# Seven raw buffers instead of three for the first twenty weight pieces of a hybrid encoder layer

## Chip, cores and metric

The kernel runs on 1 core of one Trainium2 chip. The metric is the device time of one execution in microseconds (us). TensorE is PE in the profile, its weight load PEld, VectorE DVE, ScalarE ACT, GpSimd POOL and SyncE, which issues most transfers, SP.

## What is computed

One encoder layer on 1024 tokens of width 1024 in float32, with 256 memory tokens. A mixer (gated linear attention and spatial gating, joined in an output projection), cross-attention into the memory, and a SwiGLU network, each with an RMS norm before and after:

```python
xn = rmsnorm(x, norm_mix_pre)
h = xn @ w_in                                   # q, k, v, g, gate rank, u, sv
mix = concatenate([gla_mixer(...), spatial_gating_mixer(...)], axis=-1) @ w_out
x = x + rmsnorm(mix, norm_mix_post)
xa = memory_cross_attention(rmsnorm(x, norm_x_pre), rmsnorm(mem, norm_mem), w_xq, w_xkv, w_xo)
x = x + rmsnorm(xa, norm_x_post)
f = swiglu_ffn(rmsnorm(x, norm_ffn_pre), w_ffn_gu, w_ffn_down)
return x + rmsnorm(f, norm_ffn_post)
```

In the cross-attention `kv = memn @ w_xkv`, the scores are `q · k` per head and the output goes through `w_xo`. The kernel first multiplies the memory's keys with `w_xq` and its values with `w_xo`, once for 256 memory tokens ("score weights" and "output weights"), and keeps both products in DRAM for later.

## The kernel before

**Products in three parts.** Every float32 product is made of three passes: each operand is split into a high part (a copy rounded to the fast float32 format) and a low part (the rest), and `three` (lines 1581 to 1586) adds high x high, high x low and low x high. For a weight, ScalarE writes the high part (`w_hi`, `splits_hi`, lines 503 and 505) and VectorE then the low part (`w_lo`, `splits_lo`, lines 512 and 514), after which it counts `lo_split`.

**Pieces and chunks.** The weights of all projections come in 19 chunks of 512 columns (`CHUNKS`, line 77), each in four pieces of 512 KB, numbered p = 0 to 75. Chunks 0 to 4 are keys 0, query weights 0, keys 1, query weights 1, values 0 (xk0, xq0, xk1, xq1, xv0), so pieces 0 to 19. A piece lands in a raw buffer of 4 KB per partition and is split from there into one of two chunk slots. There are three raw buffers (`raw`, line 248): piece p uses buffer p mod 3, and SP issues it once piece p-3 has its low part (`piece`, line 538). Chunk c+1 is split while chunk c is multiplied; `SPLIT_AT` (lines 179 to 191) says at which step.

**Steps.** TensorE works through a list `STEPS`: xk0 is steps 0 to 3, xq0 4 to 11, xk1 12 to 15, xq1 16 to 23, xv0 24 to 27, xv1 28 to 31, then the output weights (xo). An xk or xv step is 24 products, an xq step 12. Results of xk and xv steps are copied by ScalarE as high part (`kv_hi`, line 885) and split by VectorE (`kv_lo`, line 1226). The first xq step needs `kv_lo` of the last xk step. Results of xq steps go through ScalarE into nine staging buffers, three of them (`stage_a`, line 265) in the memory of `act_lo`, and GpSimd stores them to DRAM (line 743).

**Token tiles.** The input's eight tiles x0 to x7 (128 tokens each) pass in the same stretch through two buffers `tok`, which first hold the two memory tiles. For each: SP loads it (`x_in`, line 559) when the tile two before has been transposed; ScalarE squares and sums it (line 831); GpSimd makes the rms factor (lines 732, 735); VectorE scales it (line 1151); TensorE transposes it (line 1609); ScalarE evacuates it into `act_hi` (line 871) and VectorE into `act_lo` (line 1197). Tile t fills columns 128t to 128t+127 of `act_hi`, so tiles 4 to 7 fill columns 512 to 1023. These tables set the order by hand: tile t is transposed at steps 12, 14, 16, 18, 24, 25, 27, 29 (`X_TR`), squared at steps 7, 9, 13, 15, 18, 21, 25, 26 (`X_SQUARE`), and loaded just ahead of pieces 4, 5, 15, 16, 18, 19, 23, 24 (`X_BEFORE`).

**Order on an engine.** Each engine runs its list in program order and stops at its first unfinished wait. At step n ScalarE does: for an xk or xv result of step n-1 the copy `kv_hi` first, then the evacuation of a tile transposed at n, else the evacuation first and the copy of step n-1 after it; then the splits due at n, then the square due at n (lines 1043 to 1068). VectorE runs in the same manner (lines 1458 on), with the scaling of a tile behind the split. At tile x4 the evacuation also waits for the stores out of `stage_a` (line 867).

Of the kernel before, what the change touches and what calls it, by code (L numbers as in the profile page):

```python
# [27 lines left out]
F32 = mybir.dt.float32  # L28
# [5 lines left out]
P = 128  # L34
# [11 lines left out]
def build(nc, x, mem, norm_mix_pre, w_in, w_gate_up, b_gate, gla_onorm, sg_ln_g, sg_ln_b,  # L46
          w_spatial, b_spatial, w_out, norm_mix_post, norm_x_pre, norm_mem, w_xq, w_xkv,
          w_xo, norm_x_post, norm_ffn_pre, w_ffn_gu, w_ffn_down, norm_ffn_post, out):
    _, T, D = x.shape
    NM = mem.shape[1]  # L50
    KT, TT, MT = D // P, T // P, NM // P
    CW = 512
# [14 lines left out]
    w_in, w_xqT, w_xkv, w_xo, w_out = w_in[0], w_xq[0], w_xkv[0], w_xo[0], w_out[0]  # L67
# [14 lines left out]
           "v": (w_in, OFF_V), "g": (w_in, OFF_G), "sv": (w_in, OFF_SV), "u": (w_in, OFF_U),  # L82
           "wo": (w_out, 0), "s": (s_dram, 0), "o": (o_dram, 0)}
    NPIECE = 4 * len(CHUNKS)
    NRAW = 3

    def splits(p):
        return p + 1
# [16 lines left out]
    i = FT - 1  # L105
# [74 lines left out]
    for c, (name, b) in enumerate(CHUNKS):  # L180
        if c == 0:
            continue
        at = {("xk", 1): [("xq", 0, j) for j in (1, 2, 4, 5)],
              ("xv", 0): [("xq", 1, j) for j in (1, 2, 4, 5)]}.get((name, b))
        if (name, b) == ("o", 1):
            at = [("o", 0, j) for j in range(4)]
        if at is None:
            f, n = FIRST[c - 1], LAST[c - 1] - FIRST[c - 1] + 1
            at = [STEPS[f + (j * n) // 4] for j in range(4)]
# [22 lines left out]
    def stage_uses(no, m):  # L212
        return sum(stage_no(q) == no for q in range(m))
# [5 lines left out]
    with ctx:  # L219
# [3 lines left out]
        at = {}  # L223
# [8 lines left out]
        def place(name, shape, dt, offset):  # L232
            return nc.alloc_sbuf_tensor_at(name, shape, dt, offset=offset)
# [10 lines left out]
        act_hi = place("act_hi", [P, KT, T], F32R, at["act_hi"])  # L244
        act_lo = place("act_lo", [P, KT, T], F32R, at["act_lo"])
        w_hi = place("w_hi", [P, 2, KT, CW], F32R, at["w_hi"])
        w_lo = place("w_lo", [P, 2, KT, CW], F32R, at["w_lo"])
        raw = place("raw", [P, NRAW, 2 * CW], F32, at["raw"])

        resid = place("resid", [P, TT, D], F32, at["resid"])  # L250
        kv_hi = place("kv_hi", [P, 2 * KT, NM], F32R, at["resid"])
# [132 lines left out]
        def sem(name):  # L384
            return ctx.enter_context(nc.semaphore(name))


        raw_landed = [sem(f"raw_landed{i}") for i in range(NRAW)]
        gu_landed = [[sem(f"gu_landed{i}{h}") for h in range(2)] for i in range(2)]
        small_landed, part_landed = sem("small_landed"), sem("part_landed")  # L390
        rows_landed, rows_landed_pool, gains_landed = (sem("rows_landed"), sem("rows_landed_pool"),
# [7 lines left out]
        hi_split, lo_split = sem("hi_split"), sem("lo_split")  # L399
# [69 lines left out]
        def tr_target(g, b, hi):  # L469
            kind, i = g  # L470
            if kind == "mem":
                w = memT_hi if hi else memT_lo
                return w[:, 4 * b:4 * b + 4, i * P:(i + 1) * P]
            w = act_hi if hi else act_lo
            return w[:, 4 * b:4 * b + 4, i * P:(i + 1) * P]

        def tr_bank(g, b):
            return ps[:, TR + 2 * TR_PAIR[TRNO[g]] + b, :].rearrange("p (a n) -> p a n", a=4)


        def piece_gain(p):
            name, _ = CHUNKS[p // 4]
            if name in ("xk", "xv"):
                return pre["mem"]
            if name in ("qk", "v", "g", "sv", "u"):
                return pre["mix"]
            if name == "wo":
                return pre["gla"] if p % 4 < 2 else None
            return pre["x"] if name == "s" else None

        def split_parts(p):
            g = piece_gain(p)
            c, j = divmod(p, 4)
            r = raw[:, p % NRAW, :].rearrange("p (k n) -> p k n", k=2)
            if g is None:
                return [(None, r, lambda w: w[:, c % 2, 2 * j:2 * j + 2, :])]
            return [(g[:, 2 * j + k:2 * j + k + 1], r[:, k, :],
                     (lambda k: lambda w: w[:, c % 2, 2 * j + k, :])(k)) for k in range(2)]
# [17 lines left out]
            last.then_inc(lo_split, 1)  # L516

        def landed(eng, p):
            eng.wait_ge(raw_landed[p % NRAW], 16 * (p // NRAW + 1))

        def slot_free(eng, p):
            if p // 4 >= 2:
# [11 lines left out]
        def _(sp):  # L534
# [1 line left out]
            xd = x[0].rearrange("(t p) d -> t p d", p=P)  # L536

            def piece(p):
                if p >= NRAW:
                    q = p - NRAW  # L540
                    sp.wait_ge(lo_split, splits(q))
                (name, b), j = CHUNKS[p // 4], p % 4
                if name == "xq":

                    sp.dma_start(raw[:, p % NRAW, :],
                                 w_xqT[(4 * b + j) * P:(4 * b + j + 1) * P, :]).then_inc(raw_landed[p % NRAW], 16)
                    return
                w, off = SRC[name]
                if name in ("s", "o") and j == 0 and b == 0:
                    for no in range(9):  # L550
                        n = stage_uses(no, 16 if name == "s" else 32)
                        if n:
                            sp.wait_ge(stored[no], 16 * n)
                src = w[2 * j * P:(2 * j + 2) * P, off + b * CW:off + (b + 1) * CW]
                sp.dma_start(raw[:, p % NRAW, :].rearrange("p (k n) -> p k n", k=2),
                             src.rearrange("(k p) n -> p k n", p=P)).then_inc(raw_landed[p % NRAW], 16)


            def x_in(t):
# [5 lines left out]
            for p in range(NPIECE):  # L565
# [18 lines left out]
                c, j = divmod(p, 4)  # L584
# [225 lines left out]
        def _(act):  # L810
# [32 lines left out]
            def tr_evac(g):  # L843
                n = TRNO[g]
                act.wait_ge(tr_done, n + 1)
                if g[0] == "ws":
                    nc.scalar.activation(wsT[:, :, :].rearrange("p a b -> p (a b)"), ps[:, TR + 2 * TR_PAIR[n], :],
                                         ACT.Copy).then_inc(tr_hi, 2)
                    return
                if g[0] == "xn3":  # L850
                    t = g[1]
                    b0 = TR + 2 * TR_PAIR[n]
                    both = ps[:, b0:b0 + 2, :].rearrange("p b (a n) -> p (b a) n", a=4)
                    cols = slice(t * P, (t + 1) * P)
                    if t < 4:

                        act.wait_ge(x_back[t], 32)
                        nc.scalar.activation(resid[:, t, :].rearrange("p (a n) -> p a n", a=8), both,
                                             ACT.Copy).then_inc(x_raw, 1)
                        nc.scalar.activation(act_hi[:, :, cols], both, ACT.Copy).then_inc(tr_hi, 2)  # L860
                    else:
                        act.wait_ge(x_back[t], 32)
                        nc.scalar.activation(resid[:, t, 0:CW].rearrange("p (a n) -> p a n", a=4), both[:, 0:4, :],
                                             ACT.Copy).then_inc(tr_hi, 1)
                        nc.scalar.activation(act_hi[:, 4:8, cols], both[:, 4:8, :], ACT.Copy).then_inc(tr_hi, 1)
                    return
                if g == ("x", 4):
                    for no in range(3, 6):
                        act.wait_ge(stored[no], 16 * stage_uses(no, 16))
                for b in range(2):  # L870
                    nc.scalar.activation(tr_target(g, b, True), tr_bank(g, b), ACT.Copy).then_inc(tr_hi, 1)

            def split(p):
                if p == 0:
                    act.wait_ge(columns_ready, 1)
                landed(act, p)
                slot_free(act, p)
                splits_hi(act, split_parts(p))
# [157 lines left out]
            in_square(("mem", 1))  # L1036
            split(0)
            tr_evac(("mem", 0))
            split(1)
            tr_evac(("mem", 1))  # L1040
            split(2)
            split(3)
# [54 lines left out]
            for m in range(PAIRS):  # L1097
# [3 lines left out]
                if m + 4 in POS and pair_in_ring(m + 4):  # L1101
                    n = POS[m + 4]
# [3 lines left out]
            for t in range(TT):  # L1106
                h, j = divmod(t, 4)
# [17 lines left out]
        def _(dve):  # L1125
# [74 lines left out]
            def split(p):  # L1200
                dve.wait_ge(hi_split, splits(p))
                splits_lo(dve, split_parts(p))
# [676 lines left out]
```

## Time and profile before

| | us |
|---|---|
| median of 3 runs | 1327.23 |
| lowest and highest run | 1327.18, 1332.33 |
| the profiled execution, its own time | 1333.67 |
| span of the profiled execution | 1331.8 |
| TensorE busy in it | 1288.9 (97%) |
| mean granted TensorE clock in it | 0.991 of full |

All durations and moments below are from the one profiled execution, counted from the start of its span. Its own time is 1.9 us more than its span and 6.4 us more than the median of the runs. "Idle before" in a row is how long the engine had stood when the instruction began, and "<-" names what released it.

### The profile page before, as it was taken

The page shows a single profiled execution, that of the slowest core. Times are in us where ns is not written, and L with a number is a line of the kernel's source. Part 1 is how long each engine was busy: PE and PEld are TensorE (multiplying, and loading weights), DVE is VectorE, ACT ScalarE, POOL GpSimd, SP SyncE. Part 2 cuts the span into 40 slices and gives each one's busy share as a digit, 9 for nine tenths or more (in the row PEclk, how much of TensorE's full clock was granted, in tenths as well). Part 3 has the DMA queues.
Part 4 walks back from the last instruction along what each step waited for, and adds up shares of the span by engine and source line. Part 5 has one row for each costly group of instructions (what it writes and reads, how often), then busy time and mean ns, then how long its engine had stood idle before and what let it go on. Part 6 is the DMA issues. An engine that isn't in the chain of part 4 may idle for free.

```text
span 1331.8 us, 17044 instructions
## 1 busy us (share of the span) xinstructions
PE 1288.9 (97%) x6409; PEld 1081.5 (81%) x6409; DVE 741.3 (56%) x1111; ACT 543.1 (41%) x1022; POOL 216.1 (16%) x340
## 2 busy tenths in 40 slices
PE   6889999999999999999998999999999999999996
PEld 5888798778888888888876888888888888888885
DVE  4564341336443474454688667666766666655645
ACT  5776142342132363344454333333333334445431
POOL 1222000111000120002110000001555445000012
PEclk9999999999999999999998999999999999999998
DMA  6778221111123111112123555554444457797723
GB/s 235 243 233 266 95 64 48 33 32 48 64 95 111 48 48 44 52 49 95 48 80 144 188 185 214 190 185 177 172 174 166 151 187 246 258 364 233 229 87 118
DMA packets 75777, 189.71 MB, mean 142 GB/s; under 512 B 9456, under 2 KB 10032, under 8 KB 75696
## 3 DMA queue, kind: packets, MB, share of 16 engines
q1 hardware_dynamic: 64128, 151.35, 34.1%
q0 software_dynamic: 11520, 37.27, 7.5%
q8 instruction: 51, 0.84, 0.3%
q14 instruction: 30, 0.25, 0.1%
q10 hardware_dynamic: 48, 0.01, 0.0%
HBM read 137.22 MB, written 51.38 MB: 142 GB/s over the span
## 4 chain that ended last, share of the span: by engine, by line
PE 88%; DVE 3%; DMA 3%; ACT 2%; issue 2%; POOL 1%; DVEq 0%; SPq 0%; ACTq 0%; POOLq 0%
PE ps L1584 28%; PE ps L1586 28%; PE ps L1585 28%; PE ps L1609 2%; DMA tok<-in_x 1%; DVE w_lo L514 1%; DMA wraw<-in_w_ffn_gu 1%; ACT ps L831 1%; PE ps L1683 1%; POOL rstd L735 0%; DMA wsT<-in_b_spatial 0%; ACT w_hi L505 0%; PE ps L1657 0%; DMA raw<-in_w_xkv 0%; DMA score_weights<-stage_a 0%
## 5 line engine op out<-in xcount | busy, mean ns | idle before, releaser
L1584 PE MATMUL ps<-w_hi,act_hi 128*128 128x512 f32 (+1 forms) x704 | 273.4, 388 | 0.0
L1586 PE MATMUL ps<-w_hi,act_lo 128*128 128x512 f32 (+1 forms) x704 | 267.7, 380 | 0.0
L1585 PE MATMUL ps<-w_lo,act_hi 128*128 128x512 f32 (+1 forms) x704 | 267.4, 380 | 0.0
L1586 PEld LDWEIGHTS ps<-w_hi,act_lo 128*128 128x128 f32 x704 | 132.4, 188 | 25.5
L1584 PEld LDWEIGHTS ps<-w_hi,act_hi 128*128 128x128 f32 x704 | 132.5, 188 | 25.2 <-issue 1.5
L1585 PEld LDWEIGHTS ps<-w_lo,act_hi 128*128 128x128 f32 x704 | 132.6, 188 | 23.7
L1585 PE MATMUL ps<-act_lo,w_hi 128*128 128x512 f32 x384 | 149.4, 389 | 0.0
L1358 DVE TENSOR_TENSOR w_lo<-wraw,w_hi 128x512 fp32r<-128x512 f32 x132 | 99.4, 756 | 85.9 <-ACT w_hi L967 85.9
L1584 PE MATMUL ps<-sums_hi,w_hi 128*128 128x512 f32 x352 | 138.4, 393 | 5.0 <-ACT ffn L1019 2.6
L1586 PE MATMUL ps<-sums_hi,w_lo 128*128 128x512 f32 x352 | 138.3, 393 | 0.0
L967 ACT ACTIVATE w_hi<-wraw 128x512 fp32r<-128x512 f32 x132 | 82.6, 628 | 88.2 <-PE ps L1586 75.9
L1584 PE MATMUL ps<-act_hi,w_hi 128*128 128x512 f32 x296 | 115.4, 390 | 0.0
L1586 PE MATMUL ps<-act_hi,w_lo 128*128 128x512 f32 x296 | 115.2, 389 | 0.0
L1364 DVE TENSOR_TENSOR w_lo<-wraw,w_hi 128x1024 fp32r<-128x1024 f32 x53 | 70.6, 1334 | 58.7 <-ACT w_hi L978 58.4
L1584 PE MATMUL ps<-w_hi 128*128 128x512 f32 x264 | 102.7, 389 | 0.0
L1585 PE MATMUL ps<-w_lo,w_hi 128*128 128x512 f32 x264 | 102.7, 389 | 0.0
L1586 PE MATMUL ps<-w_hi,w_lo 128*128 128x512 f32 x264 | 102.7, 389 | 0.0
L514 DVE SCALAR_TENSOR_TENSOR w_lo<-raw,columns,w_hi 128x512 fp32r<-128x512 f32 x96 | 67.6, 748 | 54.6 <-ACT w_hi L505 54.5
L978 ACT ACTIVATE w_hi<-wraw 128x1024 fp32r<-128x1024 f32 x53 | 56.2, 1061 | 70.8 <-PE ps L1586 53.8
L1585 PEld LDWEIGHTS ps<-act_lo,w_hi 128*128 128x128 f32 x384 | 72.1, 188 | 14.9
L1584 PEld LDWEIGHTS ps<-sums_hi,w_hi 128*128 128x128 f32 x352 | 66.6, 189 | 20.4 <-issue 6.5
L1586 PEld LDWEIGHTS ps<-sums_hi,w_lo 128*128 128x128 f32 x352 | 66.9, 190 | 14.0
(242 smaller groups left out, 2199.4 us busy)
## 6 DMA issues: line engine op xcount, KB each, us to landing
wraw<-in_w_ffn_gu SPq DMA_DIRECT2D x44, 512.0 KB, 4.4
hidden_a<-ffn POOLq DMA_DIRECT2D x44, 256.0 KB, 3.4
hidden_s<-ffn POOLq DMA_DIRECT2D x44, 256.0 KB, 2.4
raw<-in_w_in SPq DMA_DIRECT2D x20, 512.0 KB, 3.6
wraw<-hidden_s SPq DMA_DIRECT2D x35, 256.0 KB, 3.5
raw<-in_w_xkv SPq DMA_DIRECT2D x16, 512.0 KB, 5.3
wraw<-down_sums SPq DMA_DIRECT2D x31, 256.0 KB, 4.7
wraw<-in_w_ffn_down SPq DMA_DIRECT2D x27, 256.0 KB, 4.0
```

What stands on the lines that cost most here:

```text
L514: last = nc.vector.scalar_tensor_tensor(out=dst(w_lo), in0=r, scalar=g, in1=h, op0=ALU.mult, op1=ALU.subtract)
L831: ins = nc.scalar.activation(junk[:, 0:w], p_, ACT.Square, scale=sc, accum_out=ss[:, s % 2, i:i + 1])
L967: nc.scalar.activation(w_hi[:, 1, n % RING, :], b_of(kind, i), ACT.Copy).then_inc(ring_hi, 1)
L978: nc.scalar.activation(pair_at(m, True), pairs[n % 4], ACT.Copy).then_inc(ring_hi, 2)
L1358: nc.vector.tensor_tensor(w_lo[:, 1, n % RING, :], b_of(kind, i), w_hi[:, 1, n % RING, :].bitcast(F32), ALU.subtract).then_inc(ring_lo, 1)
L1364: nc.vector.tensor_tensor(pair_at(m, False), pairs[n % 4], pair_at(m, True).bitcast(F32), ALU.subtract).then_inc(ring_lo, 2)
L1584: nc.tensor.matmul(out_, lh, rh, start=first, stop=False, skip_group_check=onto)
L1585: nc.tensor.matmul(out_, lh, rl, start=False, stop=False, skip_group_check=onto)
L1586: return nc.tensor.matmul(out_, ll, rh, start=False, stop=last, skip_group_check=onto)
L1609: ins = nc.tensor.transpose(ps[:, bank_, (j % 4) * P:(j % 4 + 1) * P], s, ident[:, :])
L1683: ins = nc.tensor.matmul(sg_psum(t, h), wsT[:, h, :], half[:, t, h * P:(h + 1) * P], start=True, stop=True)
```

## The change

For the first twenty pieces there are seven raw buffers: the three of before, and four more (`raw_act`) in columns 512 to 1023 of `act_hi`, which tiles x4 to x7 fill later. Piece p < 20 uses buffer p mod 7 and waits for piece p-7; piece 20 on uses buffer (p-20) mod 3 and waits for the last piece before it in that buffer (20, 21 and 22 for 14, 15 and 16, then p-3). Each buffer has its own semaphore. The query weight pieces, whose 4 KB rows went to one contiguous run, are now written as two runs of 2 KB. ScalarE waits for the low part of piece 19 before it evacuates x4.

```diff
--- before.py
+++ after.py
@@ -82,7 +82,18 @@
            "v": (w_in, OFF_V), "g": (w_in, OFF_G), "sv": (w_in, OFF_SV), "u": (w_in, OFF_U),
            "wo": (w_out, 0), "s": (s_dram, 0), "o": (o_dram, 0)}
     NPIECE = 4 * len(CHUNKS)
-    NRAW = 3
+
+
+    NRAW, NRAW_DEEP, DEEP = 3, 7, 20
+
+    def raw_no(p):
+        return p % NRAW_DEEP if p < DEEP else (p - DEEP) % NRAW
+
+    def raw_uses(p):
+        return sum(raw_no(q) == raw_no(p) for q in range(p))
+
+    def raw_before(p):
+        return max((q for q in range(p) if raw_no(q) == raw_no(p)), default=None)
 
     def splits(p):
         return p + 1
@@ -245,7 +256,13 @@
         act_lo = place("act_lo", [P, KT, T], F32R, at["act_lo"])
         w_hi = place("w_hi", [P, 2, KT, CW], F32R, at["w_hi"])
         w_lo = place("w_lo", [P, 2, KT, CW], F32R, at["w_lo"])
-        raw = place("raw", [P, NRAW, 2 * CW], F32, at["raw"])
+        raw = place("raw", [P, NRAW, 2, CW], F32, at["raw"])
+        raw_act = place("raw_act", [P, KT, T], F32, at["act_hi"])
+
+        def raw_buf(p):
+            no = raw_no(p)
+            return raw[:, no, :, :] if no < NRAW else raw_act[:, 2 * (no - NRAW):2 * (no - NRAW) + 2, CW:T]
+
 
         resid = place("resid", [P, TT, D], F32, at["resid"])
         kv_hi = place("kv_hi", [P, 2 * KT, NM], F32R, at["resid"])
@@ -385,7 +402,7 @@
             return ctx.enter_context(nc.semaphore(name))
 
 
-        raw_landed = [sem(f"raw_landed{i}") for i in range(NRAW)]
+        raw_landed = [sem(f"raw_landed{i}") for i in range(NRAW_DEEP)]
         gu_landed = [[sem(f"gu_landed{i}{h}") for h in range(2)] for i in range(2)]
         small_landed, part_landed = sem("small_landed"), sem("part_landed")
         rows_landed, rows_landed_pool, gains_landed = (sem("rows_landed"), sem("rows_landed_pool"),
@@ -491,7 +508,7 @@
         def split_parts(p):
             g = piece_gain(p)
             c, j = divmod(p, 4)
-            r = raw[:, p % NRAW, :].rearrange("p (k n) -> p k n", k=2)
+            r = raw_buf(p)
             if g is None:
                 return [(None, r, lambda w: w[:, c % 2, 2 * j:2 * j + 2, :])]
             return [(g[:, 2 * j + k:2 * j + k + 1], r[:, k, :],
@@ -516,7 +533,7 @@
             last.then_inc(lo_split, 1)
 
         def landed(eng, p):
-            eng.wait_ge(raw_landed[p % NRAW], 16 * (p // NRAW + 1))
+            eng.wait_ge(raw_landed[raw_no(p)], 16 * (raw_uses(p) + 1))
 
         def slot_free(eng, p):
             if p // 4 >= 2:
@@ -536,14 +553,13 @@
             xd = x[0].rearrange("(t p) d -> t p d", p=P)
 
             def piece(p):
-                if p >= NRAW:
-                    q = p - NRAW
-                    sp.wait_ge(lo_split, splits(q))
+                if raw_before(p) is not None:
+                    sp.wait_ge(lo_split, splits(raw_before(p)))
                 (name, b), j = CHUNKS[p // 4], p % 4
                 if name == "xq":
 
-                    sp.dma_start(raw[:, p % NRAW, :],
-                                 w_xqT[(4 * b + j) * P:(4 * b + j + 1) * P, :]).then_inc(raw_landed[p % NRAW], 16)
+                    sp.dma_start(raw_buf(p), w_xqT[(4 * b + j) * P:(4 * b + j + 1) * P, :].rearrange(
+                        "p (k n) -> p k n", k=2)).then_inc(raw_landed[raw_no(p)], 16)
                     return
                 w, off = SRC[name]
                 if name in ("s", "o") and j == 0 and b == 0:
@@ -552,8 +568,7 @@
                         if n:
                             sp.wait_ge(stored[no], 16 * n)
                 src = w[2 * j * P:(2 * j + 2) * P, off + b * CW:off + (b + 1) * CW]
-                sp.dma_start(raw[:, p % NRAW, :].rearrange("p (k n) -> p k n", k=2),
-                             src.rearrange("(k p) n -> p k n", p=P)).then_inc(raw_landed[p % NRAW], 16)
+                sp.dma_start(raw_buf(p), src.rearrange("(k p) n -> p k n", p=P)).then_inc(raw_landed[raw_no(p)], 16)
 
 
             def x_in(t):
@@ -865,6 +880,7 @@
                         nc.scalar.activation(act_hi[:, 4:8, cols], both[:, 4:8, :], ACT.Copy).then_inc(tr_hi, 1)
                     return
                 if g == ("x", 4):
+                    act.wait_ge(lo_split, splits(DEEP - 1))
                     for no in range(3, 6):
                         act.wait_ge(stored[no], 16 * stage_uses(no, 16))
                 for b in range(2):
```

## Rows read from the trace of the kernel before

**Rows 1.** page, part 1: busy time, share of the span, instructions by engine

```profile
PE 1288.9 (97%) x6409; PEld 1081.5 (81%) x6409; DVE 741.3 (56%) x1111; ACT 543.1 (41%) x1022; POOL 216.1 (16%) x340
```

**Rows 2.** busy us per 10 us, PE to POOL; clock, DMA share, GB/s

```profile
60.00:70.00 10.00, 7.92 (x54) 7.95 (x55) 4.99 (x9) 4.59 (x9) 1.89 (x4) 0.83 0.66 214
...
90.00:100.00 10.00, 7.40 (x52) 7.20 (x51) 5.64 (x10) 5.62 (x12) 0.86 (x2) 0.86 0.38 129
...
120.00:130.00 10.00, 10.00 (x48) 8.29 (x47) 4.84 (x7) 8.25 (x15) 3.46 (x7) 1.00 0.98 340
```

**Rows 3.** timeline of PE: start, us, instruction, idle time before it

```profile
31.60 0.36 PE L1584 MATMUL ps<-kv_hi,w_hi 128*128 128x256 f32 x1 [1.02 <-DVE kv_lo L1226]
...
44.87 0.39 PE L1584 MATMUL ps<-memT_hi,w_hi 128*128 128x256 f32 x1 [0.65 <-ACT stage_a L893]
...
62.08 0.36 PE L1584 MATMUL ps<-kv_hi,w_hi 128*128 128x256 f32 x1 [3.69 <-DVE kv_lo L1226]
...
97.33 0.58 PE L1584 MATMUL ps<-memT_hi,w_hi 128*128 128x256 f32 x1 [2.60 <-DVE w_lo L514]
```

**Rows 4.** chain that ended last, in order of time: start, us, what

```profile
2.09 6.22 DMA wsT<-in_b_spatial
...
36.59 4.86 DMA raw<-in_w_xkv
...
44.67 7.88 DMA tok<-in_x
...
74.87 4.82 DMA score_weights<-stage_a
...
84.48 6.54 DMA tok<-in_x
```

**Rows 5.** timeline of ACT: split 11, square of x2, kv_hi, square of x7

```profile
41.48 1.34 ACT L505 ACTIVATE w_hi<-raw,columns 128x512 fp32r<-128x512 f32 x2 [0.47 <-DMA raw<-in_w_xkv]
...
52.57 0.60 ACT L831 ACTIVATE ps<-tok 128x512 f32<-128x512 f32 x1 [3.20 <-DMA tok<-in_x]
...
59.01 0.38 ACT L885 ACTIVATE kv_hi<-ps 128x256 fp32r<-128x256 f32 x1
...
91.04 0.60 ACT L831 ACTIVATE ps<-tok 128x512 f32<-128x512 f32 x1 [2.98 <-DMA tok<-in_x]
```

**Rows 6.** timeline of DVE: scaling of x2 and of x3, then kv_lo

```profile
55.13 0.75 DVE L1151 TENSOR_SCALAR tok<-tok,rstd 128x1024 f32<-128x1024 f32 x1 [4.50 <-POOL rstd L735]
...
60.85 0.75 DVE L1151 TENSOR_SCALAR tok<-tok,rstd 128x1024 f32<-128x1024 f32 x1 [0.84 <-POOL rstd L735]
61.52 0.42 DVE L1226 TENSOR_TENSOR kv_lo<-ps,kv_hi 128x256 fp32r<-128x256 f32 x1
```

**Rows 7.** timeline of PE: transposes of x0, x1, x2, x3 and the steps behind

```profile
43.18 1.03 PE L1609 MATMUL ps<-ident,tok 128*128 128x128 f32 x8
...
50.72 1.03 PE L1609 MATMUL ps<-ident,tok 128*128 128x128 f32 x8
51.51 0.36 PE L1584 MATMUL ps<-memT_hi,w_hi 128*128 128x256 f32 x1
...
57.35 1.04 PE L1609 MATMUL ps<-ident,tok 128*128 128x128 f32 x8
...
66.47 1.09 PE L1609 MATMUL ps<-ident,tok 128*128 128x128 f32 x8
...
100.33 0.53 PE L1584 MATMUL ps<-memT_hi,w_hi 128*128 128x256 f32 x1
```

**Rows 8.** transfer of piece 2, issued at 2.7 us

```profile
DMA to landing us min/median/max: 8.0/8.0/8.0
```

**Rows 9.** transfer of tile x1, issued at 17.7 us behind piece 4

```profile
DMA to landing us min/median/max: 4.6/4.6/4.6
```

**Rows 10.** transfer of tile x5, issued at 67.6 us

```profile
DMA to landing us min/median/max: 3.8/3.8/3.8
```

**Rows 11.** score store issued by POOL at 47.1 us

```profile
DMA to landing us min/median/max: 8.4/8.4/8.4
```

## The prediction, made before the changed kernel was run

> **What bounds the kernel now.** I read the page first: TensorE is busy for 1288.9 us, 97% of the span [rows 1], so an edit pays only where TensorE stands still or is slow. The table by stage says where that is: from 120 us on TensorE is busy all of each 10 us and at full clock, while 60 to 70 us shows 7.92 us busy at a granted clock of 0.83 and 90 to 100 us shows 7.40 at 0.86 [rows 2]: full clock is 2.4 GHz, and these are mixtures with stretches at 1.2 GHz. So the change, which touches only weight pieces 0 to 19 and what they delay, works in the first 110 us and can give back only what is lost there. TensorE's own timeline splits the loss into stops [rows 3]: 1.02 us at 31.6 and 0.65 us at 44.9, then the two large ones, 3.69 us before 62.08 and 2.60 us before 97.33. The chain that ended last tells what is behind them [rows 4]: token tile x2 in transfer for 7.88 us from 44.67, and token tile x7 for 6.54 us from 84.48. The stops at 31.6 and at 110 us have no transfer behind them: the last projection of a chunk must be copied and split (kv_hi on ScalarE, kv_lo on VectorE) before the next chunk may start. Deeper weight buffers do nothing for them.
>
> How a late x2 stops TensorE must be read in program order. ScalarE waits 3.20 us for x2 and squares it at 52.57 [rows 5]. Behind it in ScalarE's order stand the copy of step 13, the evacuation of x1, splits 14 and 15 and the square of x3; only then comes kv_hi of step 15, at 59.01 [rows 5], though TensorE had finished step 15 by 57.35, when it began the transposes of x2 [rows 7]. VectorE too has the scaling of x3 (60.85) ahead of kv_lo (61.52) [rows 6]. TensorE starts step 16 at 62.08 [rows 3]. The late x7 does the same: its square at 91.04 after a wait of 2.98 us [rows 5] stands ahead of split 23, for which step 28 waits until 97.33.
>
> **The change, part by part.**
>
> (1) Order on the SP queue. Piece 3 goes out with pieces 0 to 2 instead of after the split of piece 0. Pieces 4, 5 and 6 wait for no split any more, but x0 and x1 still stand ahead of 4 and 5, and both need the transposes of the memory tokens: they go out from about 12 us. Piece p then waits for the split of p-7 instead of p-3. By 30.5 us pieces up to 14 are issued (14 waits for split 7); before, piece 14 went out at 44.29, just ahead of x2. Bytes and packets stay; only the times move. Each issue keeps its 0.33 to 0.38 us on SP, which nobody waits for. ScalarE and VectorE read a strided source of the same size, taken at 0 because the forms are elementwise.
>
> (2) The early piece 3. Its risk is the start: the gain vectors (6.22 us from 2.09) are on the chain [rows 4]. They land at 8.3 us, while piece 2, issued beside them at 2.7 us, takes 8.0 us and lands at 10.7 [rows 8]. A piece that is issued behind it adds to the end of the queue, not in front of the vectors: 0. The bound above is one piece's transfer time, 0.5 MB at the 400 GB/s of a full slice, 1.3 us. The Trainium skill (DMA: Bandwidth & Descriptors, Queues, rings and completion order) says that each DMA engine goes round robin between queues packet by packet, so a deeper SP queue would not push back another queue's small transfer; that the vectors landed ahead of piece 2 agrees.
>
> (3) Pieces 4 to 7. ScalarE waited for pieces 4 and 5, but TensorE then worked at chunk 0 from piece 0 to 3 and step 4 waits for kv_lo of step 3 alone: 0 saved, and the 1.02 us at 31.6 stays.
>
> (4) Piece 11. It was issued at 36.59 and took 4.86 us [rows 4]; ScalarE waited 0.47 us for it at 41.48 [rows 5], and TensorE's step 12 at 44.87 waited for a ScalarE copy that stands behind it [rows 3]. With the piece there, step 12 starts at 44.4: 0.47 us.
>
> (5) x2 and x3. x2 still waits for the transposes of x0, which begin at 43.18 and take 1.0 us [rows 7], so it goes out at 44.25. But pieces 12 to 14 are no longer ahead of it. Its latency: 7.88 us now; with only score stores beside it, piece 11 took 4.86 [rows 4]; x5 with nothing beside it 3.8, x1 behind one piece 4.6 [rows 9, 10]. I take 4.9, since the stores of 45 to 47 us stay: x2 lands at 49.15 instead of 52.55. Then the same instructions that ran from 52.57 to 59.01 on ScalarE, each as long as then: square 49.2 to 50.7, copy of step 13 to 51.05, evacuation of x1 to 52.4, split 14 to 53.4, copy of step 14 (TensorE ends it at 54.0) to 54.4, split 15 to 55.4. x3 goes out at 51.35 with nothing ahead (before, piece 15 was), 3.8 us, lands at 55.15: square 55.4 to 56.9. TensorE ends step 15 at 56.9, so kv_hi is no longer late. What is late next is VectorE: the scaling of a token tile ran 1.1 us behind its square for x2 (55.13, the square ended at 54.06) and 1.9 us for x3, while a VectorE split lay beside GpSimd's part [rows 6]; no split lies there now, so the scaling of x3 runs 58.0 to 58.7, kv_lo to 59.1, and step 16 starts at 59.2 instead of 62.08: **2.9 us**, (4) included. Bounds: with x2 still at 7.88 us the whole order stays, and 0.5 us is saved.
>
> (6) The clock behind it. From 62.08 to 66.47 two steps take 4.39 us [rows 3, 7]; eight such steps took 11.58 us from 31.60 to 43.18 [rows 3, 7], so two are 2.90. The 1.5 us are the clock's low level after the long stop. After (5) TensorE stands from 57.9 (x2's transposes done) to 59.2, 1.3 us; a stop of 1.02 us at 31.6 left the clock at full, one of 2.60 did not. 1.3 is nearer the first: **1.5 us** saved (bounds 0 and 1.5).
>
> (7) 63 to 84 us. ScalarE is full here, so its order simply moves 4.4 us forward. Two things could stop it. The evacuation of x4 has a new wait, for the split of piece 19, ahead of an old one for the score stores in the same memory. Queued behind it on ScalarE are the copy of step 23 and split 20, and TensorE waits for those. Split 19 is done before the last of these stores is even 3 us old, and that store lands at 79.7 (74.87 plus 4.82) [rows 4]: the new wait costs 0. The store itself meets a new crowd: x5 now leads pieces 19 to 22, issued one after the other from 63.2 us, 2.6 MB or some 7 us of transfer, until about 71, and the store goes out at 70.5. Nearly out: I keep 4.8 us. Bounds: 3.8 as the lone x5, and 8.4 as a store that was issued at 47.1 amid five transfers [rows 10, 11].
>
> (8) x7. It stands behind piece 23, which waits for the split of piece 20, since from piece 20 on there are three buffers again: SP issues x7 at 84.48 [rows 4] right behind it, now at 80.1. But x6 and pieces 20 to 22, which filled the engines, landed long ago. Like x1 behind one piece, 4.6 us [rows 9] instead of 6.54: 84.7. ScalarE, free at 83.6, squares it then; split 23 and step 28 follow 6.3 us later (91.04 to 97.33) [rows 3, 5], at 91.0: 6.3 us early in all, **1.9 us** more. TensorE reaches that point at 90.3, so it stops 0.7 us instead of 2.60.
>
> (9) The clock behind that. The last 6 products of step 28 and the transposes of x7 take 3.00 us (97.33 to 100.33). At full clock two steps of 24 products take 5.85 (44.87 to 50.72), so 6 take 0.73, and a tile's transposes 0.79 (50.72 to 51.51) [rows 3, 7]: **1.5 us** saved.
>
> From 100 us on TensorE sets the pace and what follows it moves along. Sum: 2.9 + 1.5 + 1.9 + 1.5 = 7.8 us. The profiled execution (1333.67 us, 1.9 us outside its span) would have a span of 1324.0; the median of the runs is 6.4 us under that execution, and I carry the difference over whole: 1327.23 - 7.8 = 1319.4 us.
>
> A page's figure, in a sentence by itself: the Trainium skill (DMA: Bandwidth & Descriptors, Anatomy of one DMA) fits a transfer as 2.0 us plus its bytes at 436 GB/s, 3.2 us for 0.5 MB; with x2, x3 and x7 at that estimate the sum would be some 2 us larger, but this trace's lone x5 took 3.8.
>
> **Rivals.**
> *Only the first half comes.* x7 still takes 6.5 us, as its issue alone took 0.8 us in this trace, and the second stop and its slow stretch remain: 4.4 us, 1322.8. For it: x7 keeps its place behind a weight piece. Against: x1 in the same place took 4.6 [rows 9].
> *Token tiles stay late.* x2 shares the DMA engines with the score stores and the piece that now follows it, and takes its 7.88 us as before; the stop before step 16, the slow clock behind it and x7's latency stay: 0.5 us, 1326.7. For it: the store of 47.1 took 8.4 us [rows 11], beside x2. Against: piece 11, with stores beside it, took 4.86 [rows 4].
> *The crowd moves to the store (slower).* The burst x5, 19 to 22 holds the last score store at 8.4 us instead of 4.8: 3.6 us on ScalarE at x4's evacuation, and a stop of over 2.6 us for TensorE with its 1.5 us of slow clock. This decides from the point where the store is later than the gain of the first half; with only the 0.5 us of (4) saved it is +4.6 us, 1331.8. The rule of round robin in (2) bears on this as well: shared packet by packet the store would lose up to half its rate, which would cost it an estimated 0.7 us (0.25 MB at half of 400 GB/s), not 3.6.
> *The buffers do not fill.* If the token tiles in the SP order were what holds the pieces back, nothing would change: 1327.2. That holds for pieces 15, 16, 18 and 19, but 7 to 14 are free of it.
>
> **How the numbers follow.** Forecast 0.55; first half only 0.22; token tiles late 0.12; store slower 0.06; no effect 0.05. 0.5% of the time, about what a measurement of this kernel can tell from no change, is 6.6 us, or 1320.6: my forecast lies 1.2 us beyond. The forecast's own spread is 1317.5 (stores 1.3 us faster, x3 alone at 3.5) to 1321.5. Of its 0.55 some 0.07 ends above 1320.6, and the first rival can end below it where only one slow stretch stays (0.05): faster 0.53. Over 0.5% slower, above 1333.9, is only the far half of the third rival, with a late start on top (1.3 us, the bound of (2)) and a longer slow stretch: 0.03; that leaves 0.44 within 0.5%. The range goes past the first rival towards the second, whose ends are where the rest lies: 1317.5 to 1325.5.
>
> **What would show it.** Right: SP issues pieces 4 to 6 by 14 us and piece 14 near 30; x2 takes 5 us or less and x3 4; step 16 starts near 59 and the clock stays full behind it; ScalarE's wait for x7 is near 1 us, the stop before step 28 below 1 us; both stretches that showed 0.83 and 0.86 are near 1.0; from 110 us on everything stands 7 to 8 us earlier. Wrong: the first product later than 16.06; x2 over 6 us; a wait for the store above 2 us at x4's evacuation; a low clock after a stop of 1.3 us.

## The result: 0.29% faster, half of what was forecast

The changed kernel takes 1326.18 us (median of 20 runs, 1325.11 to 1327.23); the kernel before, in 20 runs beside it, 1329.76 us (1327.18 to 1334.22). The ratio is 0.9971, 95% interval 0.9965 to 0.9978: 3.9 us less by the ratio and 3.6 by the medians, where 7.8 us less was forecast. The forecast of 1319.4 us is missed by 6.8 us. Of these, 2.5 us lie in where it started: it was subtracted from 1327.23 us, the median of three runs, and twenty runs gave 1329.76. The rest is the gain. The profiled execution of the changed kernel has a span of 1323.5 us, 8.3 us under the profiled one of before, and was forecast at 1324.0. So the forecast fits the two profiles and misses the runs, and the question is how the profile of before stands to its other executions.

**The profile after.** Line numbers have moved by 15 to 17. TensorE, by the same three stretches as in [rows 2]:

```profile
60.00:70.00 10.00, 9.43 (x79) 9.22 (x79) 6.17 (x9) 9.44 (x19) 3.72 (x7) 1.00 0.83 270
90.00:100.00 10.00, 8.66 (x74) 8.66 (x74) 7.76 (x11) 5.12 (x9) 0.00 (x0) 1.00 0.50 164
120.00:130.00 10.00, 10.00 (x46) 8.17 (x45) 4.24 (x6) 7.27 (x13) 3.21 (x6) 1.00 0.95 323
```

TensorE is busy 9.43 and 8.66 us instead of 7.92 and 7.40, and the clock is full in both. Its stops, which answer to [rows 3]:

```profile
15.35 0.58 PE L1600 MATMUL ps<-memT_hi,w_hi 128*128 128x256 f32 x1 [2.50 <-DVE memT_lo L1213]
...
30.50 0.36 PE L1600 MATMUL ps<-kv_hi,w_hi 128*128 128x256 f32 x1 [1.02 <-DVE kv_lo L1242]
...
55.67 1.04 PE L1625 MATMUL ps<-ident,tok 128*128 128x128 f32 x8
58.06 0.36 PE L1600 MATMUL ps<-kv_hi,w_hi 128*128 128x256 f32 x1 [1.36 <-DVE kv_lo L1242]
...
61.02 1.03 PE L1625 MATMUL ps<-ident,tok 128*128 128x128 f32 x8
...
83.92 1.06 PE L1625 MATMUL ps<-ident,tok 128*128 128x128 f32 x8 [1.83 <-DVE tok L1167]
...
91.34 0.39 PE L1600 MATMUL ps<-memT_hi,w_hi 128*128 128x256 f32 x1 [1.34 <-DVE w_lo L531]
...
102.81 0.47 PE L1600 MATMUL ps<-w_hi,kv_hi 128*128 128x512 f32 x1 [0.98 <-DVE kv_lo L1242]
```

The first row is the first product. The stop for kv_lo ahead of step 4 is 1.02 us as before, and that of piece 11 (0.65 us at 44.9) is gone. The one before step 16 has shrunk from 3.69 to 1.36 us, and two steps then take 2.96 us (58.06 to 61.02) instead of 4.39. The one inside step 28 has shrunk from 2.60 to 1.34 us. One has grown: 1.83 us before the transposes of x6, which was 1.04 us. The last row is the first product of the output weights; it stood at 110.36 us in the profile of before. From here on TensorE sets the pace, and this moment is the measure in all that follows.

What SP issued, start and time first (a row with x2 or more stands for the first to the last of them):

```profile
3.30 0.51 SPq L571 DMA_DIRECT2D raw_act<-in_w_xkv  x1
11.18 0.34 SPq L576 DMA_DIRECT2D tok<-in_x  x1
11.56 0.64 SPq L561 DMA_DIRECT2D raw_act<-in_w_xq  x1
12.88 0.35 SPq L576 DMA_DIRECT2D tok<-in_x  x1
13.28 1.21 SPq L561 DMA_DIRECT2D raw_act<-in_w_xq  x2
14.53 0.60 SPq L561 DMA_DIRECT2D raw<-in_w_xq  x1
16.65 1.70 SPq L571 DMA_DIRECT2D raw<-in_w_xkv  x2
19.30 1.50 SPq L571 DMA_DIRECT2D raw_act<-in_w_xkv  x2
23.49 3.42 SPq L561 DMA_DIRECT2D raw_act<-in_w_xq  x2
29.25 0.35 SPq L561 DMA_DIRECT2D raw<-in_w_xq  x1
43.16 0.35 SPq L576 DMA_DIRECT2D tok<-in_x  x1
```

Piece 3 leaves with the first three, piece 14 at 29.25, and x2 at 43.16 finds nothing ahead of it. ScalarE's two waits for transfers that are left, of x4's evacuation and of x7's square:

```profile
75.09 1.09 ACT L887 ACTIVATE act_hi<-ps 128x512 fp32r<-128x512 f32 x2 [2.31 <-DMA score_weights<-stage_a]
...
85.06 0.60 ACT L846 ACTIVATE ps<-tok 128x512 f32<-128x512 f32 x1 [1.72 <-DMA tok<-in_x]
```

### The profile page after: what moved, and what is told of

Read it like the earlier page. It is cut to its first block, busy times and chain, and to the rows that moved or that the text cites. A ratio compares the mean times of both kernels' runs of the same rounds, so it can differ in the third digit from the quotient of the medians.

```text
span 1323.5 us, 17044 instructions
## 1 busy us (share of the span) xinstructions
PE 1285.4 (97%) x6409; PEld 1078.2 (81%) x6409; DVE 739.6 (56%) x1111; ACT 542.9 (41%) x1022; POOL 215.5 (16%) x340
## 4 chain that ended last, share of the span: by engine, by line
PE 91%; DVE 3%; ACT 2%; DMA 1%; issue 1%; POOL 1%; DVEq 0%; SPq 0%; ACTq 0%; POOLq 0%
PE ps L1600 29%; PE ps L1602 29%; PE ps L1601 29%; PE ps L1625 3%; PE ps L1699 1%; DVE w_lo L531 1%; ACT ps L846 1%; DMA score_weights<-stage_a 0%; DMA wsT<-in_b_spatial 0%; POOL rstd L750 0%; PE ps L1673 0%; DMA tok<-in_x 0%; DVE w_lo L1374 0%; DVE state L1364 0%; PE ps L1756 0%
## 5 line engine op out<-in xcount | busy, mean ns | idle before, releaser
L531 DVE SCALAR_TENSOR_TENSOR w_lo<-raw,columns,w_hi 128x512 fp32r<-128x512 f32 x84 | 59.2, 748 | 49.7 <-ACT w_hi L522 49.6
```

Source lines behind the costliest of these rows:

```text
L531: last = nc.vector.scalar_tensor_tensor(out=dst(w_lo), in0=r, scalar=g, in1=h, op0=ALU.mult, op1=ALU.subtract)
```

## Experiments

**The kernel before, three more profiles.** No edit but a comment. The theory (A) was that the first profile of before caught stops and low-clock stretches that most executions don't have in full; the rival (B) that every execution has them and the spread of the runs comes from later.

> The kernel before, unchanged, to see how its executions differ. Theory A (the profiled execution of before was a slow one: its two stops before 62 and 97 us and the slow clock behind them are not there, or shorter, in most executions): the spans spread over 4 us or more, and another profile differs from the first mainly between 40 and 100 us, by up to 6 us at the first product of the output weights (110.36 us in the first). Theory B (every execution has both stops; the spread comes from later stages): that moment is within 1 us of 110.4 in each profile, and the differences in span arise behind it.

> The kernel before once more, for another profile. Theory A: the first product of the output weights lies anywhere from 104 to 110.4 us, and the stops before step 16 and before the last products of step 28 differ from 3.69 and 2.60 us. Theory B: 110.4 within 1 us, stops as before within 0.5 us.

> A third profile of the kernel before, with the same expectations as the second: theory A 104 to 110.4 us for the first product of the output weights, theory B within 1 us of 110.4.

The first ran at 1330.37 us (12 runs, 1328.3 to 1333.63; ratio to before 1.0003, interval 0.999 to 1.0016), and the three profiled executions at 1329.93, 1332.59 and 1334.13 us. In the first, which lies 0.4 us under its median, TensorE's stops are:

```profile
31.12 0.36 PE L1584 MATMUL ps<-kv_hi,w_hi 128*128 128x256 f32 x1 [1.02 <-DVE kv_lo L1226]
...
60.07 0.36 PE L1584 MATMUL ps<-kv_hi,w_hi 128*128 128x256 f32 x1 [2.32 <-DVE kv_lo L1226]
...
85.19 1.06 PE L1609 MATMUL ps<-ident,tok 128*128 128x128 f32 x8 [1.10 <-DVE tok L1151]
...
93.51 0.58 PE L1584 MATMUL ps<-memT_hi,w_hi 128*128 128x256 f32 x1 [2.24 <-DVE w_lo L514]
...
106.48 0.47 PE L1584 MATMUL ps<-w_hi,kv_hi 128*128 128x512 f32 x1 [0.98 <-DVE kv_lo L1226]
```

(`tok` is a token tile, here x6, and `w_lo` the low part of piece 23.) The table by stretch has, in each row, the stretch, its length, TensorE's busy time, the granted clock, the DMA share and GB/s. It shows the full clock behind the stop before step 16 and a slow one behind that in step 28:

```profile
61.00:66.00 5.00, 5.00 (x45) 1.00 0.68 210
94.00:99.00 5.00, 5.00 (x34) 0.72 0.62 209
```

In the second profile the stop before step 16 is 2.90 us and the clock is slow behind both:

```profile
60.76 0.35 PE L1584 MATMUL ps<-kv_hi,w_hi 128*128 128x256 f32 x1 [2.90 <-DVE kv_lo L1226]
```

```profile
61.00:66.00 5.00, 5.00 (x32) 0.66 0.65 252
94.00:99.00 5.00, 2.96 (x15) 0.72 0.32 103
```

| execution of before | x2 to landing | stop before step 16 | stop in step 28 | slow clock behind | first output-weight product | span |
|---|---|---|---|---|---|---|
| first profile | 7.9 | 3.69 | 2.60 | both | 110.36 | 1331.8 |
| near the median | 6.4 | 2.32 | 2.24 | second | 106.48 | 1327.9 |
| second | 7.1 | 2.90 | 3.32 | both | 109.08 | 1330.6 |
| third | 7.2 | 3.05 | 2.69 | both | 109.87 | 1332.1 |

The first output-weight product moves by 3.9 us between them, and from there to the end they take 1221.4, 1221.4, 1221.5 and 1222.2 us. In these four executions the spread of the kernel before arises where theory A has it, and not where B has it. The execution on which the forecast was built was the latest of the four at that point.

**Keeping TensorE busy in the stops.** Products whose results are overwritten fill the two stops of the kernel before:

```diff
                 wait_free(pe, n)
+                if (kind, b, t) == ("xq", 1, 0):
+                    for _ in range(24):
+                        nc.tensor.matmul(bank(n, NM), memT_hi[:, 0, 0:P], memT_hi[:, 0, :], start=True, stop=True)
...
+                        if (kind, b, t, k) == ("xv", 1, 0, 6):
+                            wait_free(pe, n + 1)
+                            for _ in range(16):
+                                nc.tensor.matmul(bank(n + 1, NM), memT_hi[:, 0, 0:P], memT_hi[:, 0, :],
+                                                 start=True, stop=True)
```

> The kernel before with 24 products of 256 columns, whose results are overwritten, in the stop before step 16, and 16 in the stop before the last products of step 28. They keep TensorE busy for about 2.9 and 1.9 us without changing any wait. Theory A: where both stops come with the slow clock the gain is 3 us, but most executions lack one or both, so the median moves by 1 to 2 us and the spread shrinks. Theory B: every execution loses 3.0 us to the slow clock, so the median is 3 us faster (ratio 0.9977).

It measured 1329.26 us against 1330.26 (ratio 0.9988, interval 0.9976 to 1.0), 11 runs from 1327.43 to 1330.24, where before spans 1326.38 to 1334.58. In its profile the clock is full in both stretches:

```profile
60.00:70.00 10.00, 9.43 (x80) 1.00 0.83 288
90.00:100.00 10.00, 10.00 (x86) 1.00 0.46 159
```

The slow ends of the spread are gone. The ratio gives 1.6 us, by the medians 1.0; the 3.0 us that the clock cost by the first profile is the very end of the interval. This is the net gain and not the whole price of the clock. In this execution (1329.90 us, 0.6 above the median) x6 takes 8.7 us to land, and TensorE stops 2.49 us for it:

```profile
87.61 1.06 PE L1609 MATMUL ps<-ident,tok 128*128 128x128 f32 x8 [2.49 <-DVE tok L1151]
```

Its first output-weight product stands at 106.82 us, no earlier than the 106.48 of the execution near the median with one slow stretch. So part of what a full clock gives back here is waited away at the next late tile. What the runs show is that keeping the clock full bought a median execution 1.0 to 1.6 us, a third to a half of the 3.0 that I took.

**Seven buffers for twelve pieces.** After piece 11 the kernel has three again:

```diff
-    NRAW, NRAW_DEEP, DEEP = 3, 7, 20
+    NRAW, NRAW_DEEP, DEEP = 3, 7, 12
```

> Seven buffers for the first twelve pieces only; from piece 12 on three, so pieces 13 and 14 still leave early and x2 has none of them ahead, while everything from piece 15 on is timed as before. If the two halves are separate (x2 and x3 first, x7 second): the stop before step 16 shrinks to 1.4 to 2 us with a full clock, that before the last products of step 28 stays at 2.2 to 3.3 us with a slow clock; median 1.5 to 2.5 us under before. If only the whole of the twenty pieces clears the transfers: under 0.7 us. If the gain is all in the first half: the full 3.6 us.

> The changed kernel, unchanged, beside the ones below. Theory A (a typical execution of the kernel before has stops of 2.3 to 2.9 us and one slow-clock stretch, not 3.7, 2.6 and two): 3.5 to 4.5 us under the median of before, spread of runs near 2 us.

The changed kernel again: 1326.42 us against 1330.11 (ratio 0.9968, interval 0.9957 to 0.9979), as in its first measurement. With twelve deep pieces: 1328.15 us, ratio 0.9982 (0.9972 to 0.9992). x2 takes 3.7 us, x3 3.5, and the stop before step 16 is that of the changed kernel; but the second stop is 1.97 us, and the clock behind it slow:

```profile
58.35 0.36 PE L1600 MATMUL ps<-kv_hi,w_hi 128*128 128x256 f32 x1 [1.36 <-DVE kv_lo L1242]
...
92.13 0.39 PE L1600 MATMUL ps<-memT_hi,w_hi 128*128 128x256 f32 x1 [1.97 <-DVE w_lo L531]
```

```profile
60.00:70.00 10.00, 9.43 (x80) 1.00 0.79 259
90.00:100.00 10.00, 8.03 (x55) 0.83 0.36 112
```

The halves are separate, and worth by the medians some 2 us (deep12 against before) and 1.7 us (the changed kernel against deep12, where the two intervals overlap a little).

**x2 ahead of piece 14, three buffers.**

```diff
-    X_BEFORE = dict(zip((4, 5, 15, 16, 18, 19, 23, 24), range(TT)))
+    X_BEFORE = dict(zip((4, 5, 14, 16, 18, 19, 23, 24), range(TT)))
```

> The kernel before with three buffers, but token tile x2 is loaded ahead of piece 14 instead of piece 15, so that it has one weight piece less in front of it. If the pieces queued ahead of x2 set its latency: it falls from 6.3 to 7.9 us to about 5.5, the stop before step 16 shrinks by 1 us and the slow clock there is gone in most executions: 1 to 2 us under before. If the score stores beside it set it: latency over 6.3 us, no change within 0.5 us. Piece 14 leaves 0.4 us later, needed 10 us later.

1328.6 us against 1330.11 (ratio 0.9988, 0.9977 to 0.9998). x2 now takes 4.9 us (5.1 in a second kernel with this order, below), so the pieces queued ahead of it set most of its latency and not the stores beside it. Its profiled execution (1331.21 us) lies 2.6 us above its median, with a stop of 2.62 us and both slow stretches: x3, which still has piece 15 ahead of it, takes 5.3 us, and ScalarE waits 1.14 us for it. That the slow clock is gone in most executions, as I had expected, this doesn't show, and neither does it show where the gain of the runs arises. One reordered load buys 1.5 us by the medians, of the changed kernel's 3.7; the interval runs from 0.3 to 3.1.

**x6 and x7 one piece earlier**, in the changed kernel:

```diff
-    X_BEFORE = dict(zip((4, 5, 15, 16, 18, 19, 23, 24), range(TT)))
+    X_BEFORE = dict(zip((4, 5, 15, 16, 18, 19, 22, 23), range(TT)))
```

> The changed kernel with x6 ahead of piece 22 and x7 ahead of piece 23, so that x7 waits for the transposes of x5 (about 76.3 us plus those 1.0) and no longer for split 20 (79.3). x7 leaves 2 us earlier, ScalarE's wait of 1.72 us for it goes, the stop of 1.34 us in step 28 goes, the 1.83 us before the transposes of x6 stay: 1.3 us faster than the changed kernel. If instead split 23, whose piece leaves later behind x7, takes its place: no change within 0.4 us.

1325.75 us, ratio 0.9958 (0.9944 to 0.9972), 0.7 us under the changed kernel of the same measurement by the medians, with intervals that overlap: half of the 1.3 us expected, if that. x7 leaves at 77.65 instead of 79.8 to 80.2 us but takes 6.7 us instead of 5.3 to 5.5, and ScalarE still waits for it. What I had not expected is the first row below: the wait for the last score store is 0.83 us instead of 2.31, and the stop before the transposes of x6, which was to stay at 1.83 us, is 0.36.

```profile
74.88 1.09 ACT L887 ACTIVATE act_hi<-ps 128x512 fp32r<-128x512 f32 x2 [0.83 <-DMA score_weights<-stage_a]
...
84.33 0.60 ACT L846 ACTIVATE ps<-tok 128x512 f32<-128x512 f32 x1 [1.18 <-DMA tok<-in_x]
```

**x4's evacuation behind split 20**, on ScalarE and in the same way on VectorE, so that the wait for the last score store has work ahead of it:

```diff
                 for g in TR_AT[n]:
-                    if g[0] != "mem":
+                    if g[0] != "mem" and g != ("x", 4):
                         tr_evac(g)
...
                 for p in SPLIT_AT[n]:
                     split(p)
+                if ("x", 4) in TR_AT[n]:
+                    tr_evac(("x", 4))
```

> The changed kernel, with ScalarE and VectorE evacuating token tile x4 after the copy of step 23 and split 20 instead of ahead of them. ScalarE's wait for the last score store (2.31 us in the changed kernel's profile) then lies behind 1.9 us of work that is due anyway, and piece 23 and x7 leave some 2 us earlier. If that wait is what holds the order up between 75 and 92 us: the stops of 1.83 us (transposes of x6) and 1.34 us (step 28) shrink by 1.5 to 2 us together, median 1.5 to 2 us under the changed kernel's (near 1324.6). If x6 and x7 themselves limit: under 0.5 us.

> The same with x6 ahead of piece 22 and x7 ahead of piece 23. Both gains if they are separate: 2.2 to 3 us under the changed kernel, no slow clock, stops before 80 to 95 us under 0.5 us each, median near 1323.7. If both take away the same wait: as the better of the two alone.

> Three buffers as before, x2 ahead of piece 14, and the x4 evacuation moved: how much the order alone gives without deeper buffers. The store wait is 0.6 us in that kernel, so the move gives at most 0.6 us there: 1327.5 to 1328.5, some 2 us slower than the changed kernel. If it comes within 0.5 us of the changed kernel, the deeper buffers were not needed for the gain.

Their before took 1330.89 us. The move alone in the changed kernel: 1325.37, ratio 0.9957 (0.9943 to 0.997). With x6 and x7 earlier too: 1324.81, ratio 0.9954 (0.994 to 0.9968). The move with three buffers and x2 ahead of piece 14: 1328.36, ratio 0.9975 (0.9965 to 0.9986). The move gives 1.5 to 1.9 us on top of the change, as expected (5.5 us under before by the medians, against 3.6 and 3.7), but neither kernel was timed side by side with the changed one, and the intervals of the ratios overlap a little. The stop before the transposes of x6 is gone, and that in step 28 is 1.86 us instead of 1.34; what is late next is x7, for which ScalarE waits 2.01 us. With x6 and x7 earlier too it has the lowest median here, 6.1 us under before, but the two gains hardly add, and the stops don't fall under 0.5 us as I had expected. Its TensorE stops and ScalarE's wait:

```profile
57.80 0.36 PE L1604 MATMUL ps<-kv_hi,w_hi 128*128 128x256 f32 x1 [1.36 <-DVE kv_lo L1244]
...
88.97 0.38 PE L1604 MATMUL ps<-memT_hi,w_hi 128*128 128x256 f32 x1 [1.12 <-DVE w_lo L531]
...
100.42 0.47 PE L1604 MATMUL ps<-w_hi,kv_hi 128*128 128x512 f32 x1 [0.98 <-DVE kv_lo L1244]
```

```profile
82.68 0.60 ACT L846 ACTIVATE ps<-tok 128x512 f32<-128x512 f32 x1 [1.25 <-DMA tok<-in_x]
```

Order alone, with three buffers, gives 2.5 us by the medians and 3.3 by the ratio, 0.6 to 1.1 us short of the changed kernel and not the 2 us that I expected. The intervals (0.9965 to 0.9986 against 0.9965 to 0.9978) overlap, so these runs don't tell the two apart. I missed this: I had priced the move at no more than the wait for the store, 0.6 us, but by bringing piece 23 and x7 forward it also shrinks the stop in step 28, to 0.67 us in its profile, with a full clock behind it. The deeper buffers pay beside the moved evacuation too: 1325.37 us with them, 1328.36 without, in the same measurement (ratios 0.9957 and 0.9975).

## Why the prediction was wrong, point by point

| stretch | first profile of before | near the median | after | forecast gain | gain against the first | against the median one |
|---|---|---|---|---|---|---|
| step 4 to step 16 | 30.48 | 28.95 | 27.56 | 2.9 | 2.9 | 1.4 |
| to the transposes of x6 | 26.55 | 25.12 | 25.86 | 1.5 | 0.7 | -0.7 |
| to the last products of step 28 | 8.70 | 8.32 | 7.42 | 1.9 | 1.3 | 0.9 |
| to the first output-weight product | 13.03 | 12.97 | 11.47 | 1.5 | 1.6 | 1.5 |
| sum | 78.76 | 75.36 | 72.31 | 7.8 | 6.5 | 3.1 |

Each entry is a difference of two moments in TensorE's timeline (31.60, 62.08, 88.63, 97.33 and 110.36 for the first profile, the rows above for the others). The row of 88.63, not shown before, is:

```profile
88.63 1.06 PE L1609 MATMUL ps<-ident,tok 128*128 128x128 f32 x8 [1.04 <-DVE tok L1151]
```

**The step that failed** is the last one of the sum: "the median of the runs is 6.4 us under that execution, and I carry the difference over whole". That difference was the warning. Every stop and both slow stretches were sized on an execution that later proved slower than all but 7 of 97 runs of the kernel before, and what makes it slow is just what the change takes away: x2 at 7.88 us (6.4 near the median) and a slow clock behind the stop before step 16 (none near the median). A part of the 7.8 us was therefore already missing from the median, and can't be subtracted from it again. The difference itself was misjudged too: it is 6.4 us to the median of three runs and 3.9 to that of twenty, because two of the three were among the fastest.

In the terms of the sum, against the profile near the median: (5) measured 1.4 us instead of 2.9, (6) and (7) together lost 0.7 instead of gaining 1.5, (8) measured 0.9 instead of 1.9, and only (9) held with 1.5. That is 3.1 us between step 4 and the output weights, and 3.9 over the runs. Outside that stretch the two profiles differ by 1.3 us more (0.3 at the first product, 0.4 up to step 4, 0.7 behind the first output-weight product), to which the forecast gave nothing and which these runs don't explain. Such differences are also why the forecast span of 1324.0 us was met so closely. The four terms gave 6.5 of the 8.3 us between the first two profiles, and 1.8 us came from outside them: that agreement is luck.

(1) Right: the order on SP is as worked out, pieces 4 to 6 by 14.5 us (14 was forecast) and piece 14 at 29.25.

(2) Right: the early piece 3 costs nothing. The first product stands at 15.35 us instead of 16.06, but the kernel before shows 15.48 to 15.61 in its other profiles, so the change isn't shown to be the cause. It adds 0.7 us to the difference of the spans.

(3) and (4) Right: the stop of 1.02 us stays, that of 0.65 is gone.

(5) The mechanism is right: x2 and x3 land in 3.6 us each (4.9 and 3.8 taken), ScalarE copies kv_hi on time, and VectorE's scaling of x3 is what is late next, with a stop of 1.36 us where 1.3 was forecast. The size, 2.9 us, is that of the first profile; against the one near the median it is 1.4.

(6) The clock stays full behind a stop of 1.36 us, as forecast; but the 1.5 us it gives back are lost in only part of the executions of before. In three of the four profiles they are.

(7) The new wait costs nothing, as forecast. The old one behind it, for the score store, was taken at 4.8 us and took 5.62: ScalarE waits 2.31 us instead of 1.52, and the stop before the transposes of x6 grows to 1.83. A wait above 2 us was among the prediction's own signs of being wrong. The row of before is:

```profile
79.80 1.09 ACT L871 ACTIVATE act_hi<-ps 128x512 fp32r<-128x512 f32 x2 [1.52 <-DMA score_weights<-stage_a]
```

The runs speak for the burst behind x5 as a part of the cause. In the two kernels that load x6 ahead of piece 22, this piece leaves only at 74.05 and 72.51 us, after the store, and the store takes 4.1 and 3.9 us. In the changed kernel, its second profile and the moved evacuation, with piece 22 in the burst, it takes 5.6, 5.8 and 5.6. The burst is not needed for a slow store, though: with twelve deep pieces, which leave one by one here, it takes 5.5 us and the wait is 2.17. So what the store shares the DMA engines with is only in part settled. With no slow clock in front, the kernel near the median is through this stretch 0.7 us sooner than the changed one.

(8) x7 takes 5.3 us, not 4.6, so the stop is 1.34 and not 0.7 us, and 1.3 us are gained instead of 1.9.

(9) Right: full clock, 1.6 us. All four profiles of before have this slow stretch.

Of the rivals, "token tiles stay late" is refuted by x2's 3.6 us. "The crowd moves to the store" is refuted in its size: the store took 5.62 us, not 8.4, though it did become slower. The buffers do fill. "Only the first half comes" gave a shift of 4.4 us, near the 3.9 measured, but for a reason that the profile refutes: both halves came, each smaller.

## What to carry over

Compare the profiled execution's time with the median of the runs before any term is sized: if it lies several us above, its stops are longer than most executions have them, and those that hang on a transfer's latency or on the clock have to be priced at a part. Three runs are too few for that median: here it rose by 2.5 us with twenty. Where a wait hangs on transfers queued in one order, look at the order before buying buffers: a token tile loaded one place earlier gave 1.5 us with no memory at all (interval 0.3 to 3.1), and an evacuation moved behind work that was due anyway gave 1.5 to 1.9 us on top of the deep buffers. Both together, with three buffers, came within what these runs can tell of the changed kernel.

## What was not expected of the hardware

The length of a stop alone does not tell whether the clock falls behind it: full behind 2.32 us in one profile of before and behind 1.86 us in that of the moved evacuation, slow (0.5 of full, 1.2 GHz) behind 2.24 us in the same profile of before and behind 1.97 us with twelve deep pieces. A slow stretch has to be priced as something that comes in part of the executions.

The same 512 KB load of x2 took 3.5 to 3.8 us with nothing queued closely ahead of it (4.3 in one profile), 4.9 and 5.1 with one piece and 6.4 to 7.9 with two; with the same queue it differed by 1.5 us between executions of one kernel, and in the four profiles of before it goes with the stop before step 16 (2.32 us at 6.4, 3.69 at 7.9). The changed kernel's runs span 2.1 us, those of before beside them 7.0. The Trainium skill (DMA: Bandwidth & Descriptors, Anatomy of one DMA) fits 2.0 us plus the bytes at 436 GB/s to transfers that GpSimd issues, which is an estimated 3.2 us for this size. SyncE's loads of x2 with nothing closely ahead of them took 0.3 to 0.6 us more, and 1.1 us in one profile.
